# Small fp32 matmuls of a decoder layer set between the high and low halves of the next weight chunk

### Which function is being tuned?

```python
h = rmsnorm(x, norm_mix_g)                     # D = 2048
z = h @ w_in                                   # q, k, v, gates of 4 GLA heads and 16 HGRN heads, merge gates
o_gla, s_gla = chunked_gated_linear_attention(gla_q, gla_k, gla_v, gla_log_a, s_gla)
o_hgrn, s_hgrn = chunked_gated_linear_attention(h_q, 1 - f, h_i, log(f), s_hgrn)
o_mix = sigmoid(mix_a) * head_gated_norm(o_gla, ...) + sigmoid(mix_b) * head_gated_norm(o_hgrn, ...)
x = x + o_mix @ w_out
mq = rmsnorm(x, norm_xattn_g) @ w_mem_q        # 4 heads of 512 over 256 memory rows
x = x + (softmax(mq @ mem_k.T * MEM_DH ** -0.5) @ mem_v) @ w_mem_o
u = rmsnorm(x, norm_ffn_g) @ w_ffn_up          # D_FF = 5504, two halves
x = x + (silu(causal_conv3(u_gate)) * u_value) @ w_ffn_down
y = rmsnorm(x, norm_final_g)
```

### What was edited?

The rows of small matmuls `scores`, `outputs` and `att_values` are each cut into two parts, the second called `..._late`. A new list, `between`, takes from the small work of chunk i the late parts, `sample_state`, the second `mixed_tokens`, and a `merge` that does not stand alone. These are issued inside chunk i+1, when its high half has been issued and before its low half. Nothing is moved where chunk i+1 is one of the unsplit chunks, of the FFN, or of the down projection, nor for the last two heads of `att_values`. The work itself and its operands stay the same.

```diff
--- before.py
+++ after.py
@@ -325,6 +325,7 @@
         act[VALUE_END[g]].append(("keep_values", g))
         at = MARKS["outputs", g]
         pe[at].append(("outputs", g))
+        pe[at].append(("outputs_late", g))
         if g in STATE_GROUPS:
             act[at].append(("prompt_state", g))
         dve[at].append(("outputs", g))
@@ -342,6 +343,7 @@
     for g in range(NG):
         at = MARKS["scores", g]
         pe[at].append(("scores", g))
+        pe[at].append(("scores_late", g))
         act[at].append(("keep_keys", g))
         dve[at].append(("keep_scores", g))
         at = MARKS["sums", g]
@@ -399,6 +401,7 @@
         pe[e + 2].append(("turn_probs", b))
         act[e + 2].append(("keep_probs", b))
         pe[e + 4].append(("att_values", b))
+        pe[e + 4].append(("att_values_late", b))
         act[e + 4].append(("att_high", b))
         dve[e + 4].append(("att_low", b))
         block_stages(BMO + b, "residual")
@@ -407,10 +410,20 @@
     for b in range(NUP):
         block_stages(BUP + 2 * b, "up_gate")
         block_stages(BUP + 2 * b + 1, "up_value")
-    return pe, act, dve
-
-
-PE_AT, ACT_AT, DVE_AT = schedule()
+    between = [[] for _ in range(NCH + 8)]
+    for i in range(NCH - 1):
+        st = STEPS[i + 1]
+        if i + 1 in WHOLE or st["kind"] == "d" or st["kind"] == "m" and st["block"] >= BUP:
+            continue
+        small = [w for w, _ in pe[i]]
+        put = lambda w, x: (w == "sample_state" or w.endswith("_late") and not (w == "att_values_late" and x >= 2)
+                            or w == "mixed_tokens" and x[1] == 1 or w == "merge" and len(small) > 1)
+        between[i + 1] = [(w, x) for w, x in pe[i] if put(w, x)]
+        pe[i] = [(w, x) for w, x in pe[i] if not put(w, x)]
+    return pe, between, act, dve
+
+
+PE_AT, PE_BETWEEN, ACT_AT, DVE_AT = schedule()
 
 
 def comes_first(what, arg):
@@ -733,6 +746,7 @@
                 pe.wait_ge(high, split_number(i))
                 for k in range(QK):
                     pe.matmul(dst, X[:, q * QK + k, :], wh[:, k, :], start=(q == 0 and k == 0), stop=False)
+                small_work(PE_BETWEEN[i])
                 pe.wait_ge(low, split_number(i))
                 for k in range(QK):
                     mm = pe.matmul(dst, X[:, q * QK + k, :], wl[:, k, :], start=False, stop=(st["last"] and k == QK - 1))
@@ -835,6 +851,8 @@
                                                start=(k == 0 and part == 0 and j == 0), stop=(k == KT - 1 and part == 1), skip_group_check=True)
                     if (e + 1) * MK == (q + 1) * QK:
                         mm.then_inc(done, 1)
+                    else:
+                        small_work(PE_BETWEEN[i])
 
             def down(i, st):
 
@@ -900,26 +918,39 @@
                         for b in range(2):
                             mm = pe.transpose(VB[1 + b][:, t * P:(t + 1) * P], cum[:, t, b * P:(b + 1) * P], ident[:])
                 mm.then_inc(S("keys_turned"), 1)
+                some_scores(g, 0, nt // 2)
+
+            def scores_late(g):
+
+                t0, nt = group_tiles(g)
+                some_scores(g, nt // 2, nt).then_inc(S("scores_done"), 1)
+
+            def some_scores(g, u0, u1):
+
+                t0, nt = group_tiles(g)
+                nh = 1 if is_gla(g) else HPG
                 per = nt // nh
-                for j in range(nh):
-                    for t in range(per):
-                        u = j * per + t
+                for u in range(u0, u1):
+                        j, t = u // per, u % per
                         first, last = t == 0, t == per - 1
                         for rows, keys, q, at, n in ((P, kS[:, u, 0:P], q_pr[:, u, :], j * NPR, NPR),
                                                      (P, kS[:, u, P:2 * P], qq[:, u, 0:2 * NPR], (HPG + 2 * j) * NPR, 2 * NPR),
                                                      (2 * L, ks2[:, u, :], q_in[:, u, NPR:T], 3 * HPG * NPR + j * L, L)):
                             mm = pe.matmul(KB[0][0:rows, at:at + n], keys, q, start=(first and at == 0), stop=last, skip_group_check=True)
-                mm.then_inc(S("scores_done"), 1)
+                return mm
 
             def outputs(g):
 
-                t0, nt = group_tiles(g)
-                gla, state = is_gla(g), g in STATE_GROUPS
                 pe.wait_ge(S("value_kept"), g + 1)
                 pe.wait_ge(S("keys_kept"), g + 1)
                 pe.wait_ge(S("scores_kept"), g + 1)
                 pe.wait_ge(S("s0_in"), 16 * (g + 1))
-                for j in range(4):
+                some_outputs(g, 0, 2)
+
+            def some_outputs(g, j0, j1):
+
+                gla, state = is_gla(g), g in STATE_GROUPS
+                for j in range(j0, j1):
                     h = 0 if gla else j
                     c, at = slice(j * P, (j + 1) * P), j * T
                     if state:
@@ -932,7 +963,13 @@
                         st = s0[:, t, c] if gla else s0[:, 0, c]
                         mm = pe.matmul(VB[0][:, at + NPR:at + T], st, q_sample[g % 2][:, t if gla else j, :], start=False,
                                        stop=(t == 1 or not gla), skip_group_check=True)
-                mm.then_inc(S("outputs_done"), 1)
+                return mm
+
+            def outputs_late(g):
+
+                t0, nt = group_tiles(g)
+                gla, state = is_gla(g), g in STATE_GROUPS
+                some_outputs(g, 2, 4).then_inc(S("outputs_done"), 1)
                 if state:
                     for t in range(nt):
                         for b in range(2):
@@ -990,19 +1027,30 @@
                 pe.wait_ge(S(f"cache_v_in{b}"), 16)
                 if b:
                     pe.wait_ge(S("att_low"), b)
-                for d in range(4):
+                some_values(b, 0, 2)
+
+            def att_values_late(b):
+
+                some_values(b, 2, 4).then_inc(S("att_done"), 1)
+
+            def some_values(b, d0, d1):
+
+                for d in range(d0, d1):
                     for c0, c1, val in ((0, NPR, mv), (NPR, T, cv_)):
                         for t in range(MT):
                             mm = pe.matmul(VB[1][:, d * T + c0:d * T + c1], val[:, t, b * MD + d * P:b * MD + (d + 1) * P], prT[:, t, c0:c1],
                                            start=(t == 0), stop=(t == MT - 1))
-                mm.then_inc(S("att_done"), 1)
+                return mm
 
             def norm_sum(k):
                 pe.wait_ge(S("norm_reduced"), k + 1)
                 one_sum(S("norm_summed"))
 
             def after(i):
-                for what, arg in PE_AT[i]:
+                small_work(PE_AT[i])
+
+            def small_work(items):
+                for what, arg in items:
                     if what == "merge":
                         merge(arg, STEPS[BLOCK_END[arg]]["width"])
                     elif what == "mem_sum":
@@ -1027,7 +1075,8 @@
                     elif what == "decay_logits":
                         decay_logits(*arg)
                     else:
-                        {"scores": scores, "outputs": outputs, "sample_state": sample_state, "head_sums": head_sums, "att_scores": att_scores,
+                        {"scores": scores, "scores_late": scores_late, "outputs": outputs, "outputs_late": outputs_late,
+                         "att_values_late": att_values_late, "sample_state": sample_state, "head_sums": head_sums, "att_scores": att_scores,
                          "turn_probs": turn_probs, "att_values": att_values, "norm_sum": norm_sum}[what](arg)
 
             pe.wait_ge(S("made"), 2)
```

### Where does the old version spend its time?

The page is one execution under the profiler, slowest core; times in us unless marked ns, Lnnn a source line. Parts: engine busy times, 40 slices in busy tenths (PEclk is TensorE's granted clock), DMA queues, the critical chain, the costliest instruction groups (busy, mean ns, idle before and its releaser), DMA issues.

```text
span 1438.8 us, 16892 instructions; the slowest of 8 cores (1418.7 to 1438.8 us)
## 1 busy us (share of the span) xinstructions
PE 1281.1 (89%) x6864; PEld 941.6 (65%) x6864; DVE 1042.8 (72%) x1112; ACT 789.7 (55%) x798; POOL 20.5 (1%) x39
## 2 busy tenths in 40 slices
PE   4999999889998999899999999889688888887776
PEld 1666868667695979778899777657444454454433
DVE  6465895775878698877666766545678888887777
ACT  3344554564656474675633655544556656565655
POOL 0000000000000000000000000100000000000000
PEclk9999999888998999899999999988889999998999
DMA  9956775776968576876745986996999999999994
GB/s 284 321 190 220 244 240 203 256 252 206 297 209 286 177 283 229 274 257 245 264 148 186 348 290 242 292 303 233 320 327 341 344 337 345 341 325 340 346 341 198
DMA packets 56996, 391.42 MB, mean 272 GB/s; under 512 B 6940, under 2 KB 7936, under 8 KB 12048
## 3 DMA queue, kind: packets, MB, share of 16 engines
q1 hardware_dynamic: 53192, 373.90, 75.7%
q0 software_dynamic: 3728, 16.45, 3.6%
HBM read 385.46 MB, written 4.87 MB: 271 GB/s over the span
## 4 chain that ended last, share of the span: by engine, by line
PE 56%; DVE 18%; DMA 16%; ACT 7%; issue 3%; DVEq 0%; SPq 0%; ACTq 0%
DMA raw<-in_w_rest 13%; DVE wL L1382 11%; PE B L738 6%; PE B L735 6%; PE B L755 6%; PE B L756 5%; PE B L759 5%; ACT wH L1075 4%; PE B L783 3%; PE B L784 3%; PE B L793 3%; DMA raw<-in_w_heads 3%; PE B L872 2%; PE B L812 2%; PE B L726 2%
## 5 line engine op out<-in xcount | busy, mean ns | idle before, releaser
L1382 DVE TENSOR_TENSOR wL<-raw,wH 128x2048 fp32r<-128x2048 f32 (+1 forms) x336 | 757.6, 2277 | 224.8 <-ACT wH L1075 223.9
L1075 ACT ACTIVATE wH<-raw 128x2048 fp32r<-128x2048 f32 (+1 forms) x336 | 632.3, 1899 | 211.1 <-DMA raw<-in_w_rest 78.5
L738 PE MATMUL B<-wL,XA 128*84 128x512 f32 (+1 forms) x692 | 201.4, 415 | 20.0 <-DVE wL L1382 19.3
L735 PE MATMUL B<-wH,XA 128*84 128x512 f32 (+1 forms) x692 | 202.2, 416 | 19.0 <-ACT wH L1075 13.9
L738 PEld LDWEIGHTS B<-wL,XA 128*84 128x84 f32 x692 | 108.2, 161 | 89.9 <-DVE wL L1382 37.5
L735 PEld LDWEIGHTS B<-wH,XA 128*84 128x84 f32 x692 | 103.5, 160 | 73.1 <-ACT wH L1075 19.0
L755 PE MATMUL B<-hH,wH 128*128 128x264 f32 x384 | 99.0, 294 | 0.0
L756 PE MATMUL B<-hL,wH 128*128 128x264 f32 x384 | 97.7, 291 | 0.0
L872 PEld LDWEIGHTS B<-stack,Z 84*128 84x128 f32 x428 | 61.0, 211 | 38.7 <-ACT Z L1075 20.2
L872 PE MATMUL B<-stack,Z 84*128 84x42 f32 x428 | 60.6, 296 | 24.4 <-ACT Z L1075 14.0
L726 PE MATMUL B<-raw,hN 128*42 128x512 f32 (+1 forms) x152 | 71.4, 620 | 9.7 <-DMA raw<-in_w_heads 9.7
(11 more groups left out here) (270 smaller groups left out, 1638.7 us busy)
## 6 DMA issues: line engine op xcount, KB each, us to landing
raw<-in_w_rest SPq DMA_DIRECT2D x187, 1024.0 KB, 17.8
raw<-in_w_heads SPq DMA_DIRECT2D x160, 1024.0 KB, 7.1
raw<-in_w_rest SPq DMA_DIRECT2D x8, 768.0 KB, 20.9
xa<-in_xa SPq DMA_DIRECT2D x1, 2112.0 KB, 11.7
gtok<-in_xtok POOLq DMA_DIRECT2D x1, 2048.0 KB, 15.3
s0g<-in_s_gla POOLq DMA_DIRECT2D x4, 512.0 KB, 7.1
out_gla_s<-s0g POOLq DMA_DIRECT2D x4, 512.0 KB, 2.9
mem<-in_mem POOLq DMA_DIRECT2D x1, 2048.0 KB, 16.5
```

The source lines that it names most:

```text
L735: pe.matmul(dst, X[:, q * QK + k, :], wh[:, k, :], start=(q == 0 and k == 0), stop=False)
L738: mm = pe.matmul(dst, X[:, q * QK + k, :], wl[:, k, :], start=False, stop=(st["last"] and k == QK - 1))
L1075: return act.activation(dst, src, ACT.Copy, scale=scale)
L1382: return dve.tensor_tensor(dst, x, y, op)
```

### How long did it take before?

| quantity | value |
|---|---|
| median time of 3 runs | 1456.86 us (1456.06 to 1461.89) |
| span of the profiled execution, slowest core (2) | 1438.8 us |
| spans of all cores | 1418.7 to 1438.8 us |
| mean granted TensorE clock by core | 0.922 to 0.940 |
| TensorE busy | 1281.1 us, 89% of the span |
| VectorE busy | 1042.8 us, 72% |
| ScalarE busy | 789.7 us, 55% |
| HBM read and written | 271 GB/s over the span |
| chain that ended last | PE 56%, DVE 18%, DMA 16%, ACT 7% |

### What was expected?

TensorE was taken to bound most of the affected stretch, busy 492.92 of 528.00 us from 216 to 744 us. Savings of 13.6 us less 2 us for handovers gave 12 us off 1456.86: 1445 us, range 1428 to 1461.

### What happened to the run time?

The kernel now needs 0.51% more time.

The changed kernel is slower: 1464.73 us in the median against 1457.76 us for the kernel before, each over 20 runs, a ratio of 1.0051 with a 95% interval from 1.0031 to 1.0070. By the ratio that is 7.4 us more, between 4.5 and 10.2 us (the two medians, over all runs, are 7.0 us apart). Undisturbed runs alone enter the ratio, here and in the experiments. The profiled execution took 1462.45 us with a span of 1460.4 us. The profiled execution of before has a span of 1438.8 us, some 16 us under what its median would give, so its spans can't be compared with those of after. Single stages are compared over all eight cores and over several kernels that share their order of work.

A forecast was written before the change was run, and what follows sets the result against it.

The forecast's parts named there:

- Slow stretches that cost TensorE 48 us between 216 and 744 us, in about fourteen pieces: From 216 to 744 us the mean granted clock of 0.91 costs TensorE 48 us, in fourteen slow stretches.
- The price of one stretch of 6.8 us: A slow stretch beginning within 458 to 460 us, at clock 0.50, takes about 3.4 us of work.
- Half of the eight stretches that the rows cause avoided or harmless, for 13.6 us off: Of fourteen stretches from 216 to 744 us, eight come from small rows; four avoided or harmless save 3.4 us each.
- Late handovers that catch VectorE waiting, for 2 us: Handovers to VectorE come one high half later and catch it waiting in perhaps two cases, costing 2 us.
- The strongest way to a slower kernel: Clock falls as often; sixteen output and score handovers come 1.08 us later in series: 17 us, 1474 us; slower over 0.5%: 0.14.

### Why was the prediction wrong?

The forecast was 1445 us, 12 us faster than the kernel before, and at most 1461 us. Measured were 1464.73 against 1457.76 us over 20 runs each, slower by 0.51% (0.31 to 0.70%).

**The main cause.** A stage is given here by VectorE's splits, each of which makes the low half of one chunk, counted from 0. The state groups are the first two groups of heads, the mixed groups the other six, which begin with the mixed-tokens products. The moved pieces hold TensorE at the lower of its two clock levels (1.2 instead of 2.4 GHz) for longer. From the 18th to the 150th split, the stage of the head groups but the first, some 606 us of the kernel before, TensorE spends 104.6 us at the low level instead of 78.9 us (mean of eight cores), while its idle time stays at 31.4 against 31.6 us. Eight kernels with the small work in different orders, eight cores each, give 64 durations of this stage. A least-squares line through them is 538 us + 0.44 x time at the low clock + 1.04 x idle time, and it misses by 1.1 us (root mean square). So 25.7 us more at the low clock are worth 11.3 us in these two profiled executions. Part of that is how executions differ: with the same order of work from the 60th to the 150th split, two kernels differ by 6.4 us (416.9 and 423.3 us) and by 14.0 us at the low clock. What repeats in every kernel with the same order of work is this: around the first state group, up to the 18th split, the change gains 2.4 us (148.8 against 151.2 us), around the second, from there to the 42nd split, 2.8 us (111.8 against 114.6 us), and in the next stretch, up to the 60th split, with the first mixed tokens, outputs and the scores around them, it loses 7.5 us (82.6 against 75.1 us). The sum is a loss of 2.3 us of the 7.4 us measured. From the 60th to the 150th split the two kernels with the changed order average 3.1 us more than the two with the old one (423.2 against 420.1 us), less than the 6.4 us by which the latter differ. With it the sum is 5.4 us; where the other 2 us of the loss arise is not settled.

**Slow stretches that cost TensorE 48 us between 216 and 744 us, in about fourteen pieces: right for the core that was read, high for the mean core.** Core 2 of the kernel before was at the low clock for 95.6 us there, in 16 pieces. The eight cores range from 51 to 106 us; their mean is 78.9 us in 14.9 stretches of 5.3 us between the 18th and the 150th split. The price of one stretch of 6.8 us was about right: at 0.44 us per microsecond at the low clock it is 3.0 us, where 3.4 was taken. One of mean length is worth 2.3 us, and all of them 35 us. The Trainium skill, on the page "TensorE: Matmul & The Clock Gate", section "Terms", puts the penalty at the throttled time x (1 - K/N), which is one half here; the 0.44 of these 64 stages lies a little under it.

**Half of the eight stretches that the rows cause avoided or harmless, for 13.6 us off: the step that failed.** In its place the time at the low clock in the head stage grew by 25.7 us, worth 11.3 us more. I counted stretches and took their length for fixed at 6.8 us. Their number did fall, from 14.9 to 12.5 per core, but their mean length rose from 5.3 to 8.4 us, and the longest of a core from 7 to 14 us up to 14 to 24 us. Behind the outputs of the third group on core 2 of the kernel before, the clock fell once, and right behind the whole chunk that followed it was back. After the change that chunk is itself cut up by small pieces: outputs, high half, outputs and sample state, low half, scores, high half, scores and merge, low half. There the clock stayed low for 17.0 us, where it had been low for 6.8 us. TensorE was busy all the time, at half speed. The high half in the middle of it, 1.1 us at full speed, did not bring the clock back; it took 2.0 us itself. That it is the cutting up which keeps the clock low is argued from this place and from one more, not shown for every stretch: with whole rows between the halves the time at the low clock was 99.8 us, well over 78.9 us too.

**Which move does it.** With the small work changed in the two state groups alone, the kernel took 0.9967 times the time before (0.9902 to 1.0033). With it changed in the six mixed groups alone, the kernel took 1.0092 times the time before (1.0032 to 1.0153). Of that, parting the rows and moving the sample state alone took 1.0055 (1.0018 to 1.0092), and moving the second mixed-tokens pieces and the merges alone took 1.0042 (1.0015 to 1.0069). Neither is the single cause. With the full change but the second mixed-tokens pieces put back it was 1.0022 (0.9995 to 1.0048), and the time at the low clock in the head stage was 87.5 us for 104.6. But this took 5.4 us off the stretch from the 42nd to the 60th split, and only 1.3 us of it ahead of the 54th, where the piece stands; the rest came off behind it, where the order of work was unchanged (23.5 against 27.8 us). How much is due to the piece itself and how much to where the falls happened to lie is open. Around the state groups the same edit is right: between the 18th and the 42nd split of the changed kernel, around the second of them, seven cores were never at the low clock and one for 0.3 us, where the order of before has 7.1 to 9.4 us in the mean.

**Late handovers that catch VectorE waiting, for 2 us: small, as said.** On core 5 VectorE's wait for outputs rose from 4.6 to 15.0 us and that for scores from 8.7 to 11.0 us, but TensorE's idle time in the head stage did not grow (31.4 against 31.6 us, mean of eight cores). With the rows moved whole between the halves, and so handed over late without parting, TensorE idled 28.7 us. The strongest way to a slower kernel that I named, sixteen late handovers in series for 1474 us, is therefore not what happened; the loss came from the clock.

**The attention stage**, the last in which pieces moved, decides nothing. From the 192nd to the 210th split the changed kernel took 90.2 us and the one before 86.5 us, but a kernel that left this stage as before took 91.0 us. Behind it nothing was moved, and yet the last part, from the 210th split to the end of the last one, took 413.6 us before and 420.7 us after in the profiled executions, and up to 421.5 us in the others.

### What carries over to other kernels?

In this kernel small products cost TensorE in two ways: their own time, and the clock level that the work behind them then had. Where rows stood close together, they were best kept in one row with whole dense chunks behind it; cutting the row and putting about 1 us of dense work between the pieces went with slow phases of 13.7 and 17.0 us in place of 6.8 us, while in the state groups, where the later part of the outputs stands inside a long key tile, the same edit removed the slow phases. Why it did so there is open; whole rows at the same place had 17.3 us at the low clock. Judge such an edit by the total time at the low level, not by the number of falls, and look at the granted clock wherever an engine shows as fully busy.

### What was not expected of the hardware?

The granted clock fell while the profile, which models the ends of matmuls, showed TensorE as busy for 2.00 of 2.00 us. In the kernel before, 24 small fp32 products with moving operands of 8 and 42 columns ran in 2.8 us (319.83 to 322.61 us) without a gap, four products on 16 rows followed, and the clock fell at 323.2 us. The Trainium skill, page "TensorE: Matmul & The Clock Gate", section "HAM oscillation — how this bites in real kernels", tells of falls behind gaps with TensorE idle. The kernel before has such a fall as well: from 944 to 946 us TensorE ran nothing, and the clock was 0.61 and then 0.50. But the last idle time ahead of the fall at 323.2 us, one of 1.6 us, had ended 7.2 us earlier, and in the changed kernel the same core had no idle time over 0.1 us from 285 us to the fall at 317.9 us.

Single stages also differ from one core to the next under one program: with the order of before, the stretch from the 42nd to the 60th split took 72.5 to 72.9 us on four cores and 76.5 to 76.8 us on the other four, with 12 to 14 against 24 us at the low clock.
